# A decoder layer: routers one attention tile later, the last output projection begun with the recurrent heads, three first splits moved back

**Profiler page.** The page is one execution under the profiler, slowest core; times in us unless marked ns, Lnnn a source line. Parts: engine busy times, 40 slices in busy tenths (PEclk is TensorE's granted clock), DMA queues, the critical chain, the costliest instruction groups (busy, mean ns, idle before and its releaser), DMA issues.

```text
span 1541.9 us, 20725 instructions
## 1 busy us (share of the span) xinstructions
PE 1501.3 (97%) x7115; PEld 1045.9 (68%) x7115; DVE 1280.4 (83%) x1109; ACT 1004.9 (65%) x919; POOL 196.0 (13%) x148
## 2 busy tenths in 40 slices
PE   7999899999999999999999999999999999999997
PEld 5887555566666666666766666666667666666666
DVE  5323355679999999999999999999999999999974
ACT  5423333446777777777777777777777777777642
POOL 6000000020112211111111112111111111111000
PEclk9999799989999999999999999999999999999999
DMA  5225400449999999999999999999999999999921
GB/s 170 78 86 191 177 15 14 154 145 332 375 393 387 373 373 369 383 375 384 375 380 380 381 376 376 369 372 375 388 379 381 376 379 381 380 376 369 379 102 54
DMA packets 126384, 466.58 MB, mean 303 GB/s; under 512 B 7955, under 2 KB 8518, under 8 KB 126358
## 3 DMA queue, kind: packets, MB, share of 16 engines
q1 hardware_dynamic: 118432, 438.73, 75.1%
q0 software_dynamic: 7312, 25.40, 6.7%
q10 hardware_dynamic: 614, 2.11, 0.3%
HBM read 446.67 MB, written 19.53 MB: 302 GB/s over the span
## 4 chain that ended last, share of the span: by engine, by line
PE 94%; DVE 2%; ACT 2%; issue 1%; DMA 0%; POOL 0%; ACTq 0%; DVEq 0%; POOLq 0%
PE ps L1207 46%; PE ps L1239 23%; PE ps L1004 9%; PE ps L1020 4%; PE ps L1337 2%; PE ps L1195 1%; PE ps L1246 1%; PE ps L1222 1%; PE ps L1170 1%; PE ps L1067 1%; PE ps L1079 1%; PE ps L1093 1%; PE ps L1039 1%; PE ps L1103 1%; PE ps L1304 0%
## 5 line engine op out<-in xcount | busy, mean ns | idle before, releaser
L1520 DVE TENSOR_TENSOR HL<-W,HL 128x2048 fp32r<-128x2048 f32 x384 | 881.5, 2320 | 46.2 <-ACT HL L782 43.4
L782 ACT ACTIVATE HL<-W 128x2048 fp32r<-128x2048 f32 x382 | 731.8, 1917 | 175.7 <-PE ps L1207 101.3
L1207 PE MATMUL ps<-HL,XTh 128*96 128x512 f32 x2048 | 563.5, 397 | 0.4 <-DVE XTl L1516 0.4
L1207 PEld LDWEIGHTS ps<-HL,XTh 128*96 128x96 f32 x2048 | 323.2, 162 | 132.8 <-issue 1.9
L1207 PE MATMUL ps<-HL,XTl 128*96 128x512 f32 x1024 | 319.7, 393 | 0.0
L1239 PE MATMUL ps<-HL,HIDTh 128*96 128x512 f32 x1024 | 280.9, 396 | 1.7 <-DVE HIDTl L1548 1.3
L1239 PEld LDWEIGHTS ps<-HL,HIDTh 128*96 128x96 f32 x1024 | 162.7, 161 | 81.8 <-issue 13.2
L1207 PEld LDWEIGHTS ps<-HL,XTl 128*96 128x96 f32 x1024 | 165.2, 161 | 70.5
L600 POOL DMA_INDIRECT y_sums<-actT,row_of x31 | 60.9, 1965 | 950.1 <-ACT actT L841 950.1
L1239 PE MATMUL ps<-HL,HIDTl 128*96 128x512 f32 x512 | 159.6, 393 | 0.0
L1239 PEld LDWEIGHTS ps<-HL,HIDTl 128*96 128x96 f32 x512 | 82.7, 161 | 35.3
(11 more groups left out here) (270 smaller groups left out, 1376.3 us busy)
## 6 DMA issues: line engine op xcount, KB each, us to landing
W<-in_w_dram SPq DMA_DIRECT2D x384, 1024.0 KB, 8.3
wst<-in_w_in_dram SPq DMA_DIRECT2D x6, 2048.0 KB, 8.5
H<-in_x_dram SPq DMA_DIRECT2D x8, 512.0 KB, 5.2
wst<-in_w_out_dram SPq DMA_DIRECT2D x2, 2048.0 KB, 10.9
W<-in_w_ple_gate_dram SPq DMA_DIRECT2D x4, 1024.0 KB, 7.9
y_sums<-M SPq DMA_DIRECT2D x1, 2688.0 KB, 15.5
f_rows<-M ACTq DMA_DIRECT2D x4, 512.0 KB, 3.4
out_dram<-TL SPq DMA_DIRECT2D x4, 512.0 KB, 2.6
```

The source lines that it names most:

```text
L782: act.activation(HL[:, k % HRING, 0], w_slot(k), ACT.Copy).then_inc(w_hi, 1)
L1207: last = pe.matmul(ps[0:CAP, 2 * h + n], xt[:, c], HL[:, s, part, cc * 1024 + n * 512:cc * 1024 + (n + 1) * 512], start=(h == 0 and c == 0 ...
L1520: dve.tensor_tensor(HL[:, k % HRING, 1], w_slot(k if ready is None else k - 4), HL[:, k % HRING, 0].bitcast(F32), ALU.subtract).then_inc(w ...
```

**Timings so far.**

- median of 3 runs: 1542.89 us (1541.31 to 1543.13)
- profiled execution: 1544.07 us, span 1541.9 us
- TensorE (PE) busy: 1501.3 us, 97%
- VectorE (DVE) busy: 1280.4 us, 83%
- ScalarE (ACT) busy: 1004.9 us, 65%
- share of the chain that ended last: PE 94%, DVE 2%, ACT 2%
- mean granted TensorE clock: 0.984

**Computes.**

```python
a = rms_norm(h, g_mix)
qa, ka, va, qg, kg, vg, rg, ag = split(a @ w_in)
o_moba = moba_attention(qa, ka, va)             # 8 softmax heads of 64
o_gla = rms_norm(gla_chunked(qg, kg, vg, log_a), g_gla_norm) * silu(rg)   # 4 recurrent heads of 128
h = h + concatenate([o_moba, o_gla]) @ w_out
f = rms_norm(h, g_ffn)
logits = f @ w_router + b_router                # 32 experts
top_vals, top_idx = top_k(logits, 4)
gates = softmax(top_vals)
# each expert on its own rows:
y = clamped_swiglu(x_rows @ w1[e] + b1[e]) @ w2[e] + b2[e]
h = h + sum of gate * y over a token's 4 experts
h = h + sigmoid(h @ w_ple_gate) * rms_norm(p @ w_ple_proj, g_ple)
out = rms_norm(h, g_final)
```

**Patch.** The routers of tiles 0 and 1 run one attention tile later, behind the first scores of that tile, and that of tile 2 runs within the last tile's projection; all write bank 2 in place of bank 3, and VectorE takes their logits at the matching later places. The last tile's projection goes to banks 5 and 4 (one for each half), and its first half begins with chunks 4 and 5. Of the first expert's splits on VectorE, 0 comes behind the ranks, 1 takes the place of 3, and 2 and 3 come behind the rest of the first token rows (`rest_x(0)`). The loads of chunks 7 and 8 move behind those of the biases.

```diff
-            for k in range(6, 9):
-                sp.wait_ge(w_lo, k - 5)
-                load_chunk(sp, 0, k, 0)
+            sp.wait_ge(w_lo, 1)
+            load_chunk(sp, 0, 6, 0)
             sp.wait_ge(lg_done, NT)
...
-            sp.wait_ge(w_lo, 4)
-            load_chunk(sp, 0, 9, 0)
+            for k in range(7, 10):
+                sp.wait_ge(w_lo, k - 5)
+                load_chunk(sp, 0, k, 0)
...
             def mix_out(t, n, c):
 
-                bank = 4 if 2 * t + n == 2 * NT - 1 else 3
+                last_tile = t == NT - 1
+                first_c, last_c = (4, 3) if last_tile and n == 0 else (0, NC - 1)
+                bank = 5 - n if last_tile else 3
+                if c == first_c:
+                    pe.wait_ge(wst_in[n], (112, 16)[n])
+                    pe.wait_ge(tg_out, t + 1)
+                    if last_tile:
+                        pe.wait_ge(s_masked, NT * MH)
+                    elif 2 * t + n >= 1:
+                        pe.wait_ge(h_ready, 2 * t + n)
                 if c == 0:
-                    pe.wait_ge(wst_in[n], (112, 16)[n])
                     pe.wait_ge(tm_out, t + 1)
-                    pe.wait_ge(tg_out, t + 1)
-                    if t >= 1 and n == 0:
-                        pe.wait_ge(lg_out, t)
-                    if 2 * t + n >= 1 and bank == 3:
-                        pe.wait_ge(h_ready, 2 * t + n)
...
-                    last = pe.matmul(ps[:, 3, 0:NE], actT[:, c, t * P:(t + 1) * P], wr[:, c], start=(c == 0), stop=(c == NC - 1))
+                    last = pe.matmul(ps[:, 2, 0:NE], actT[:, c, t * P:(t + 1) * P], wr[:, c], start=(c == 0), stop=(c == NC - 1))
...
+                    if t >= 2 and j == 0:
+                        router(t - 2)
                     if t >= 1:
                         for c in MIX_STEPS[j]:
...
+                        if t >= 2:
+                            pe.wait_ge(lg_out, t - 1)
...
                 if t >= 1:
                     turn_h(t - 1, 0)
-                    router(t - 1)
...
-            for c in range(NC):
+            for c in (4, 5):
+                mix_out(T3, 0, c)
+            router(T3 - 1)
+            for c in (6, 7, 0, 1, 2, 3):
                 mix_out(T3, 0, c)
...
                 if c == 5:
+                    pe.wait_ge(lg_out, T3)
                     turn_h(T3, 0)
...
-                logits(t)
...
+                    if t >= 2 and h == 1:
+                        logits(t - 2)
...
+            logits(T3 - 1)
             dve.wait_ge(pair_ready, 2)
...
-            split_lo(0, 0)
-            split_lo(0, 1)
             token_rows(0, T3)
-            add_mix(T3, 0)
+            add_mix(T3, 0, 5)
...
             ranks(0, T3, Jm)
+            split_lo(0, 0)
             half_turned(T3, 0, 2 * T3 + 1)
-            split_lo(0, 2)
             add_mix(T3, 1, 4)
...
-            split_lo(0, 3)
+            split_lo(0, 1)
...
             rest_x(0)
+            split_lo(0, 2)
+            split_lo(0, 3)
```

More of the change, by code:

```diff
@@ L1009, in mix_out @@
             def mix_out(t, n, c):
-                bank = 4 if 2 * t + n == 2 * NT - 1 else 3
+                last_tile = t == NT - 1
[8 more added lines that the diff above has]
+                        pe.wait_ge(h_ready, 2 * t + n)
                 if c == 0:
-                    pe.wait_ge(wst_in[n], (112, 16)[n])
                     pe.wait_ge(tm_out, t + 1)
-                    pe.wait_ge(tg_out, t + 1)
-                    if t >= 1 and n == 0:
-                        pe.wait_ge(lg_out, t)
-                    if 2 * t + n >= 1 and bank == 3:
-                        pe.wait_ge(h_ready, 2 * t + n)
-                last = pe.matmul(ps[:, bank], actT[:, c, t * P:(t + 1) * P], wst[:, n, c], start=(c == 0), stop=(c == NC - 1))
-                if c == NC - 1:
+                last = pe.matmul(ps[:, bank], actT[:, c, t * P:(t + 1) * P], wst[:, n, c], start=(c == first_c), stop=(c == last_c))
+                if c == last_c:
                     last.then_inc(wo_done, 1)
@@ L1456, in logits @@
                 dve.wait_ge(lg_done, t + 1)
-                dve.scalar_tensor_tensor(out=L[:, t], in0=ps[:, 3, 0:NE], scalar=rstd[:, 4:5], in1=b_all[:], op0=ALU.mult,
+                dve.scalar_tensor_tensor(out=L[:, t], in0=ps[:, 2, 0:NE], scalar=rstd[:, 4:5], in1=b_all[:], op0=ALU.mult,
                                          op1=ALU.add).then_inc(lg_out, 1)
```

**Outcome.** Run time stayed within half a per cent, down by 0.33%.

The changed kernel takes 1537.16 us in the median (1536.28 to 1540.99, 6 executions), the kernel before on the same chip 1543.10 us (1541.31 to 1545.61): ratio 0.9967, with an interval of 0.9955 to 0.9979. It is faster by 0.33%, and 1538.6 us with the range from 1536.5 to 1542.2 had been forecast. The profiled execution took 1536.28 us with a span of 1534.1 us, against 1544.07 and 1541.9.

What follows compares the result with a forecast made beforehand. TensorE was taken to bound the kernel from the end of attention into the experts. Waits of 1.7 us and clock of 2.9 us, given as 4.5 us in all, led to 1538.6 us, 8 in 10 between 1536.5 and 1542.2.

Steps and rivals of the forecast that it cites:

- 2.9 us for the clock: Behind the last router: TensorE more likely than not stays at 2.4 GHz for the projection's 16 matmuls, 2.9 us won.
- 1.7 for the waits: Behind the loop: TensorE idle times of 0.79 and 0.55 us and 0.35 us at the residual addition go, together 1.7 us.
- Two waits of TensorE behind the loop, 0.79 and 0.55 us: Before the last router, filled by matmuls of the recurrent heads (0.79 us); before the output projection, removed by its own bank (0.55).
- The last residual addition would come 0.35 us sooner: Behind the loop: a first split on VectorE ended at 306.28, the projection that the addition wanted at 305.93; 0.35 us won.
- Nothing inside the loop: Attention loop: two moved routers cost the same 2.1 us one tile later, tiles 2 and 3 wait as before; no gain.
- The routing tables 4.5 us later on VectorE cost nothing: Behind the first token rows: two splits of about 2.25 us delay the tables 4.5 us; TensorE takes split 6 later, nothing counted.
- The clock would stop falling behind the last router, 2.9 us: Behind the last router: wide matmuls ahead and no waits more likely than not keep TensorE at 2.4 GHz, saving 2.9 us.

**Why the prediction was right, and where its steps missed.**

The main cause is TensorE's clock. The changed kernel's mean time is 5.35 us shorter (1537.92 against 1543.27 us, 8 and 13 executions on one chip). Its mean granted clock is 0.9872 against 0.9847, so half clock (1.2 in place of 2.4 GHz), reckoned as (1 - clock) x time, cost 19.6 us in place of 23.6: 4.0 of the 5.35 us, uncertain by about 1. The other 1.3 us fits the shorter waits, about 1.0 us by the traces. The forecast had the same two terms, 2.9 us for the clock and 1.7 for the waits, and their sum, 4.5 us, was near. In part that is luck: the clock's term was smaller than measured and that of the waits larger. The time that was forecast, 1538.6 us, also lies 0.2 us above what the sum gives from the 1542.89 us then known.

- **Two waits of TensorE behind the loop, 0.79 and 0.55 us: right.** Both are gone from the trace. With the last loop router (tile 2's) put back ahead of the last tile's projection the first was there again, with 0.78 us, and that kernel was faster than the kernel before by only 1.8 us in the mean (1540.16 against 1541.92 us), 1.6 of it clock.
- **The last residual addition would come 0.35 us sooner, as no split stands before it any more: too large for the pair of traces, too small for what the moved splits do.** In the two main traces TensorE's wait there goes from 0.72 to 0.50 us, 0.22 less. But with the splits left in their old places and the rest changed, it grows to 1.93 us, because the projection ends sooner and the split is then in the way. The kernel so built ran at 1540.46 us, 0.9993 of the kernel before. Beside the new projection the splits save 1.43 us of waiting; alone they did nothing (1542.07 us, 1.0002). The two parts of the change need each other: together they were worth 5.35 us. The sum had priced them one by one against the old schedule.
- **Nothing inside the loop: missed by about 0.6 us.** In the changed kernel TensorE waits 0.46 us in tile 2 before its first transposes of that tile, where it had not waited, and 0.10, 0.09 and 0.06 us more at three other waits of tiles 2 and 3. From tile 1 to tile 3 it takes 69.28 us in place of 68.68. The same waits stand in every trace with the routers moved. With that the terms add up to 0.79 + 0.55 + 0.22 - 0.60 = about 1.0 us; 1.3 were measured, uncertain by 0.4.
- **The routing tables 4.5 us later on VectorE cost nothing: right.** The first expert's split 6, which had stood idle 2.56 us, waited for nothing any more, and TensorE took it up 3.1 us after it was done.
- **The clock would stop falling behind the last router, 2.9 us: right in direction, but the step took one trace's fall for the kernel's.** With the same TensorE program and the same two waits, and only VectorE's splits and the loads behind them moved, the clock stayed at 1.00 there and fell at 248 us instead. A fall at a given place comes in some executions and not in others. In the trace of before the fall cost the 16 matmuls 2.8 us, as forecast, but the mean gain of 4.0 us is made of more than this one place. In both traces of the changed kernel there is no short fall beside the two long stretches (at the start of attention and behind the loop) while TensorE has work, nor is there in that of the kernel with the splits put back; and the later stretch at half clock lasts 10.1 us, where it lasts 13.3 to 13.6 in the traces of the kernel before and of all five variants.

That the clock answers to what TensorE does there, and not to chance alone, is supported from the other side. With the last loop router run three times, 3.9 us of narrow matmuls (32 columns) more, the clock fell in the last of the three (and, in the same trace, at two places inside the loop where nothing was added), the mean clock went from 0.9847 to 0.9828, and the kernel took 6.2 us more in the mean, 3.2 of work and 3.0 of clock, the last uncertain by 1.1. And with four wide matmuls added ahead of that router, whose sum nothing used, the kernel did more and was no slower: 1541.67 against 1542.03 us (ratio 0.9997), 0.7 us of work paid and 1.1 us of clock won. That last difference is about twice its uncertainty. The three mean clocks, of the change and of these two runs, move the way that the reading wants; why the clock falls at one place and not at another they don't show.

The Trainium skill, TensorE: Matmul & The Clock Gate, section "What's actually happening", says that a monitor sets this clock by how busy TensorE has lately been, at one of two ratios, and that the monitor runs free of the kernel's start. The traces agree: away from its steps the granted clock is 1.00 or 0.50, and the same TensorE program had its fall at 288 us in one execution and at 248 us in another.

What stays open: how the 4.0 us divide among the places in the executions that were not profiled, and why the later half-clock stretch is 3.3 us shorter in the changed kernel. With the splits in their old places it began some 3 us behind the 1.93 us wait and lasted 13.6 us; that it is shorter in the changed kernel was seen in two traces and not taken apart. The change's gain by the mean clock (4.0 us) is larger than with the splits in their old places (1.4) or with the last loop router ahead of the wide matmuls (1.6), and the splits alone gave none; these gaps, about 2.5 us, are some twice their uncertainty. One trace says little here: the long stretch at the start of attention, which no edit touches, held 20.5 us of half clock in five of the eight traces, 17.1 in one and 13.7 in two.

**What to carry to other kernels.**

When a trace shows a half-clock stretch, count it as a chance and not as a fixed cost: compare mean clock and time over many executions, split the difference into (1 - clock) x time and the rest, and only then say what an edit did. Where narrow matmuls stand next to a wait, try putting wide matmuls there that have to be done anyway: here the change that did so, with its other parts, raised the mean clock from 0.9847 to 0.9872, and more narrow ones in the same place lowered it to 0.9828. And price the parts of a change against the schedule that the other parts leave, since a wait that costs 0.7 us in the old one can cost 1.9 us in the new.

**What the runs showed of the hardware.**

The spread of one kernel's times (1538.93 to 1545.74 us in 35 executions) is nearly all the clock: grouped by mean granted clock, the times follow it with 6.1 us for 0.004, from 1545.4 us at 0.983 to 1539.3 at 0.987. A router, 16 matmuls of 32 columns, takes as long as four matmuls of 512 columns (1.87 and 1.88 us in the changed kernel), and TensorE counts as busy in both; yet when three routers ran in a row the clock fell in the third. The place of a fall is not fixed by the program: the same program up to about 290 us had one at 288 us in one execution and at 248 us in another, and a stretch that no edit touched held between 13.7 and 20.5 us of half clock.
